# Starting the attention loop before the last tile's level sums, with the gate columns moved to its first steps

## The diff under test

The level products of tile 2 move into steps 0 and 1 of the loop, one pair of heads in each, and their sums on VectorE go between the first maxima and into the steps of blocks 0 and 1, one head at a time. The absorbed queries, which only the sample blocks (8 and 9) read, move to the end of step 4, and ScalarE's copies of them likewise. Gate columns 1 to 3 are made in steps 1-2, 3-4 and 6-7 instead of 12 to 17, each half a column (four products) ahead of the transposes, and ScalarE copies them out in the corresponding steps. The order of the banks follows. Nothing is computed that was not computed before.

```diff
--- before.py
+++ after.py
@@ -44,7 +44,8 @@
 
 CHUNK_PARTS = [(c, j) for c in range(len(CHUNKS)) for j in range(2)]
 SQUARES_AT = (5, 9, 13)
-GATE_AT = 12
+GATE_STEPS = (1, 3, 6)
+QUERIES_AT = 4
 
 MH, QL_R, KVL, NOPE, ROPE, MV = 8, 256, 128, 64, 32, 64
 MLA_SCALE = float((NOPE + ROPE) ** -0.5)
@@ -229,14 +230,15 @@
     u += [("att", 0, h) for h in range(GH)] + [("qh", h) for h in range(4)]
     u += [("att", 1, h) for h in range(GH)] + [("vh", t) for t in range(TILES)] + [("r", 0)]
     u += [("kh", g) for g in range(4)] + [("qh", h) for h in range(4, 8)]
-    u += [("att", 2, h) for h in range(GH)] + [("ql", b) for b in range(2)]
     n = len(attention_blocks())
     for i in range(n + 3):
         u += [("s", i)] if i < n else []
+        u += [("r", 1 + GATE_STEPS.index(i))] if i in GATE_STEPS else []
         u += [("pt", i - 2)] if 0 <= i - 2 < n else []
         u += [("ol", i - 3)] if 0 <= i - 3 < n else []
         u += [("o",) + CHUNK_PARTS[i], ("u",) + CHUNK_PARTS[i]] if i < len(CHUNK_PARTS) else []
-        u += [("r", 1 + (i - GATE_AT) // 2)] if i in range(GATE_AT, GATE_AT + 6, 2) else []
+        u += [("att", 2, 2 * i + b) for b in range(2)] if i < 2 else []
+        u += [("ql", b) for b in range(2)] if i == QUERIES_AT else []
     u += [("om",)]
     u += [("mo", 0, c) for c in range(2)] + [("ogT", 0)] + [("mo", 1, c) for c in range(2)]
     u += [("ogT", t) for t in (1, 2)] + [("mo", 2, c) for c in range(2)]
@@ -1079,9 +1081,9 @@
                 last.then_inc(banks.fill_sem(("kd", t)), 1)
             pe.wait_ge(lev_ready, 2 * LEVELS)
 
-            def level_products(t):
-
-                for j in range(2):
+            def level_products(t, pairs):
+
+                for j in pairs:
                     pair = [banks.open(pe, ("att", t, 2 * j + b)) for b in range(2)]
                     last = [None, None]
                     for v in range(LEVELS + 1):
@@ -1120,19 +1122,17 @@
                                      start=True, stop=True)
                 last.then_inc(banks.fill_sem(("u", c, j)), 1)
 
-            level_products(0)
+            level_products(0, range(2))
             for t in range(TILES):
                 banks.copied(pe, ("mT", t))
             pe.wait_ge(uq_in, 16 * UQ_PARTS)
             head_queries(range(0, 4))
-            level_products(1)
+            level_products(1, range(2))
             head_values()
             pe.wait_ge(w_in[3], 16)
             gate_product(0, range(8))
             head_keys()
             head_queries(range(4, 8))
-            level_products(2)
-            absorbed_queries()
             pe.wait_ge(zeroed, ZEROED)
             pe.wait_ge(state_in, 16 * GH)
             for t in range(TILES):
@@ -1200,15 +1200,19 @@
             for i in range(len(blocks) + 3):
                 if i < len(blocks):
                     scores(i)
+                for j, at in enumerate(GATE_STEPS):
+                    if i in (at, at + 1):
+                        gate_product(1 + j, range(4 * (i - at), 4 * (i - at) + 4))
                 if 0 <= i - 2 < len(blocks):
                     weights_to_keys(i - 2)
                 if i >= 3:
                     outputs(i - 3)
                 if i < len(CHUNK_PARTS):
                     chunk_out(*CHUNK_PARTS[i])
-                if i in range(GATE_AT, GATE_AT + 6):
-                    j, part = divmod(i - GATE_AT, 2)
-                    gate_product(1 + j, range(4 * part, 4 * part + 4))
+                if i < 2:
+                    level_products(2, (i,))
+                if i == QUERIES_AT:
+                    absorbed_queries()
 
             for m in range(len(blocks)):
                 banks.copied(pe, ("ol", m))
@@ -1510,9 +1514,12 @@
             for odd, hp in enumerate((slice(64, 128), slice(0, 64))):
                 act.activation(q_few_rot[hp, :].rearrange("p (h t) -> p h t", h=MH)[:, odd::2, :], q_h[hp, odd::2, SAMPLE0:], ACT.Copy)\
                    .then_inc(few_ready, 1)
-            for b in range(2):
-                copy(q_few.rearrange("p (h t) -> p h t", h=MH)[:, b::2, :], ("ql", b),
-                     lambda ps: ps[:, 0:4 * N_DEC].rearrange("p (h t) -> p h t", h=4))
+
+            def few_queries():
+                for b in range(2):
+                    copy(q_few.rearrange("p (h t) -> p h t", h=MH)[:, b::2, :], ("ql", b),
+                         lambda ps: ps[:, 0:4 * N_DEC].rearrange("p (h t) -> p h t", h=4))
+
             blocks = attention_blocks()
 
             def exp_block(m):
@@ -1535,6 +1542,8 @@
                 if m + 1 < len(blocks):
                     exp_block(m + 1)
                 chunk_copy(m + 1)
+                if m + 1 in GATE_STEPS:
+                    gate(1 + GATE_STEPS.index(m + 1))
                 ps = banks.full(act, ("pt", m))
                 if blocks[m][0] == "meta":
                     src, dst = ps[0:N_META, 0:2 * P], p_t[0:N_META, m % 2, 0:2, :]
@@ -1542,8 +1551,8 @@
                     n = len(key_tiles(blocks[m]))
                     src, dst = ps[:, 0:n * P], p_t[:, m % 2, 0:n, :]
                 act.activation(dst, src.rearrange("p (k n) -> p k n", n=P), ACT.Copy).then_inc(banks.empty_sem(("pt", m)), 1)
-                if m in range(GATE_AT, GATE_AT + 6, 2):
-                    gate(1 + (m - GATE_AT) // 2)
+                if m == QUERIES_AT - 1:
+                    few_queries()
             act.wait_ge(gss_ready, TILES)
             step(act.activation(grs[:, :], gss[:, :], ACT.Sqrt, scale=1.0 / GDV, bias=eps[:, 1:2]), grs_ready)
             for j in range(4):
@@ -1800,8 +1809,8 @@
                     ps = banks.full(dve, ("qh", h))
                     dve.tensor_tensor(q_h[:, h, :], ps[:, 0:T_COLS], turn, ALU.mult).then_inc(banks.empty_sem(("qh", h)), 1)
 
-            def sum_levels(t):
-                for h in range(GH):
+            def sum_levels(t, heads):
+                for h in heads:
                     name = ("att", t, h)
                     ps = banks.full(dve, name)
 
@@ -1829,11 +1838,10 @@
                     step.banked(ins, banks, name) if b else step(ins)
 
             dve.wait_ge(state_in, 16 * GH)
-            sum_levels(0)
+            sum_levels(0, range(GH))
             turn_queries(range(0, 4))
-            sum_levels(1)
+            sum_levels(1, range(GH))
             turn_queries(range(4, 8))
-            sum_levels(2)
 
             def square_sums(t):
                 for c, j in CHUNK_PARTS[4 * t:4 * t + 4]:
@@ -1883,13 +1891,17 @@
 
             maxima(0)
             update_state(*CHUNK_PARTS[0])
+            sum_levels(2, (0,))
             maxima(1)
+            sum_levels(2, (1,))
             for m in range(len(blocks)):
                 normalise(m)
                 if m + 2 < len(blocks):
                     maxima(m + 2)
                 if m + 1 < len(CHUNK_PARTS):
                     update_state(*CHUNK_PARTS[m + 1])
+                if m < 2:
+                    sum_levels(2, (2 + m,))
                 if m >= 2:
                     head_out(m - 2)
                 if m in SQUARES_AT:
```

## The program it belongs to

```python
def hybrid_mixer(x, ...):
    q, k, v, r, a, cq, ckv, kr = split(x @ w_in0)
    # gated linear attention: 4 heads of 64 x 128, in chunks of 64 tokens
    for each chunk:
        b = cumsum(log_gate)
        att = einsum('td,sd,tsd->ts', q, k, exp(where(causal, b_t - b_s, -inf)))
        o = (q * exp(b)) @ state + att @ v
        state = exp(b_last)[:, None] * state + (k * exp(b_last - b)).T @ v
    o_gla = rms_norm(o) * silu(r)
    # latent attention: 8 heads, block-causal over chunks of 64 tokens
    qh = rms_norm(cq) @ w_uq;  q_nope, q_rope = qh[:64], rope(qh[64:])
    q_lat = q_nope @ w_uk
    s = (q_lat @ k_lat.T + q_rope @ k_rope.T) * scale      # k_lat, k_rope: past rows and own rows
    o_mla = (softmax(masked s) @ k_lat) @ w_uv
    return concat(o_gla, o_mla) @ w_out0
```

## The kernel as it stood

| what | value |
|---|---|
| time, median of three runs | 1394.83 us (1394.47 to 1395.06) |
| the profiled execution | 1395.76 us, span 1394.0 us |
| TensorE (PE) busy | 1334.0 us, 96% |
| VectorE (DVE) busy | 607.7 us, 44% |
| ScalarE (ACT) busy | 343.2 us, 25% |
| GpSimd (POOL) busy | 46.2 us, 3% |
| chain that ended last | PE 93%, DVE 3%, ACT 2% |
| mean DMA rate | 313 GB/s |

### Its profile

How to read it: one execution, slowest core, us unless ns; L and a number is a source line. 1 busy time by engine, 2 the same in 40 slices (tenths; PEclk the granted TensorE clock), 3 DMA queues, 4 the chain that set the end, 5 groups by cost and what they waited for, 6 DMA issues and landing times.

```text
span 1394.0 us, 17816 instructions
## 1 busy us (share of the span) xinstructions
PE 1334.0 (96%) x6542; PEld 690.8 (50%) x6542; DVE 607.7 (44%) x1187; ACT 343.2 (25%) x689; POOL 46.2 (3%) x93
## 2 busy tenths in 40 slices
PE   6988989999999999999999789999999999999995
PEld 4566546555444444554444665444444554444442
DVE  0766356334343343434334774333334343333446
ACT  1633321222222222222212331222222222221213
POOL 6100101000000000000000100000000000000000
PEclk9998999999999999999999989999999999999998
DMA  9411028599989999998999724999899989998991
GB/s 280 120 48 77 16 90 333 199 386 388 385 366 409 383 376 376 392 387 345 421 389 403 267 91 154 366 388 391 341 414 383 390 359 411 388 388 357 398 398 53
DMA packets 72116, 435.71 MB, mean 313 GB/s; under 512 B 12915, under 2 KB 15075, under 8 KB 22016
## 3 DMA queue, kind: packets, MB, share of 16 engines
q1 hardware_dynamic: 69248, 428.13, 77.5%
q0 software_dynamic: 2816, 6.87, 1.6%
HBM read 433.23 MB, written 1.76 MB: 312 GB/s over the span
## 4 chain that ended last, share of the span: by engine, by line
PE 93%; DVE 3%; ACT 2%; issue 1%; DMA 1%; SPq 0%; DVEq 0%
PE bank L895 32%; PE bank L816 19%; PE bank L850 16%; PE bank L844 13%; PE bank L800 3%; PE bank L1232 2%; PE bank L905 1%; PE bank L1020 1%; PE bank L983 1%; DMA sb_x<-in_x_sample_dram 1%; PE bank L1011 0%; PE bank L1188 0%; DVE sb_ln_st L1706 0%; ACT sb_xt L1415 0%; DVE sb_x L1714 0%
## 5 line engine op out<-in xcount | busy, mean ns | idle before, releaser
L1629 DVE TENSOR_TENSOR sb_x<-sb_x,bank 128x512 f32<-128x512 f32 (+1 forms) x396 | 242.1, 679 | 103.1 <-PE bank L844 102.7
L850 PE MATMUL bank<-sb_wslot,sb_ht 128*64 128x512 f32 x1024 | 231.0, 593 | 0.0
L895 PE MATMUL bank<-sb_wslot,sb_xg_own 128*64 128x512 f32 x1024 | 226.5, 595 | 1.8 <-ACT sb_xg_own L1363 1.8
L895 PE MATMUL bank<-sb_wslot,sb_xt 128*64 128x512 f32 x1024 | 226.8, 595 | 0.0
L1652 DVE TENSOR_TENSOR sb_hh<-sb_sg,bank 128x256 f32<-128x256 f32 x64 | 27.0, 421 | 374.3 <-ACT sb_sg L1385 374.3
L1635 DVE SCALAR_TENSOR_TENSOR sb_yl<-bank,sb_gslot,sb_yh 128x512 fp32r<-128x512 f32 x128 | 96.1, 751 | 161.4 <-ACT sb_yh L1369 161.4
L1385 ACT ACTIVATE sb_sg<-bank 128x256 f32<-128x256 f32 x64 | 24.6, 384 | 552.3 <-PE bank L895 552.3
L844 PE MATMUL bank<-sb_yh,sb_place 128*128 128x512 f32 x396 | 159.4, 402 | 0.0
L844 PE MATMUL bank<-sb_yl,sb_place 128*128 128x512 f32 x396 | 156.6, 395 | 0.0
L850 PEld LDWEIGHTS bank<-sb_wslot,sb_ht 128*64 128x64 f32 x1024 | 72.8, 137 | 144.6 <-issue 140.6
L816 PE MATMUL bank<-sb_pick,sb_xh 128*128 128x512 f32 x384 | 142.9, 401 | 0.0
(11 more groups left out here) (311 smaller groups left out, 1040.8 us busy)
## 6 DMA issues: line engine op xcount, KB each, us to landing
sb_wslot<-in_moe_w_gate_dram SPq DMA_DIRECT2D x64, 2048.0 KB, 8.7
sb_wslot<-in_moe_w_up_dram SPq DMA_DIRECT2D x64, 2048.0 KB, 13.6
sb_wslot<-in_moe_w_down_dram SPq DMA_DIRECT2D x64, 2048.0 KB, 16.0
sb_w_in_hi<-in_w_in_dram SPq DMA_DIRECT2D x2, 2048.0 KB, 14.4
sb_w_in_lo<-in_w_out_dram SPq DMA_DIRECT2D x1, 4096.0 KB, 13.5
sb_w_in_lo<-in_w_in_dram SPq DMA_DIRECT2D x2, 1024.0 KB, 10.7
sb_ln_g<-in_ln_g_dram POOLq DMA_DIRECT2D x4, 512.0 KB, 4.8
sb_ln_b<-in_ln_b_dram POOLq DMA_DIRECT2D x4, 512.0 KB, 5.7
```

Of the source, the lines that this page charges most:

```text
L850: last = pe.matmul(y_b[c][64 * e:64 * e + 64, :], ht[:, k, 64 * e:64 * e + 64], w_down[u][:, e, k * D + c * 512:k * D + (c + 1) * 512], st ...
L895: last = pe.matmul(gu_b[64 * e:64 * e + 64, :], xgt[b][:, k, sl], w_gu[u][:, :, e, k * FE:(k + 1) * FE], start=k == 0, stop=k == DK_SLICES ...
L1629: dve.tensor_tensor(dst, dst, banks.tile[order[f]][0:rows, :], ALU.add).then_inc(s["added"], 1)
```

## Timing with the edit

Run time stayed within half a per cent, down by 0.32%.

The kernel after takes 1388.87 us (median of seven runs, 1388.61 to 1393.18) against 1394.83 us (median of seven, 1391.58 to 1395.46). The ratio of the two is 0.9968 with a 95% interval of 0.9958 to 0.9978, so between 3.1 and 5.9 us are gained by it; the medians lie 6.0 us apart. The profiled execution takes 1388.72 us, with a span of 1386.9 us. The forecast was a gain of 8.6 us, to 1386.2 us: the direction is right and the size is too large.

The account below looks back on a forecast made before the run. TensorE was taken to bound the stretch from 97.7 to 161 us, unevenly, with waits for VectorE and a low clock. 3.35 + 5.5 + 1.0 - 1.2 = 8.6 us gained, giving 1386.2 us, range 1383.0 to 1390.0.

Parts of the forecast that it names:

- the idle time (3.35 us): Between 97.73 and 106.44 us, TensorE's wait for VectorE's sums of the last tile's levels: 3.35 us would go.
- the low clock (5.5 us) of the first steps: Clock of 0.64 over 18.06 us behind the idle time would hold: at most 6.5 us gained, 5.5 counted.
- the earlier first maximum: At the loop's start, VectorE's first maximum, before at 104.11 us, would come 5.9 us earlier.
- 1 us more would go in the steps 8 to 11: In 124.5 to 137 us VectorE sets the pace; first sum of squares moves under gate columns, saving about 1 us.
- the late steps without their columns would give back 1.2 us: From 137 to 161 us, the 9.9 us left hardly covers VectorE's 8.93 busy us and hand-offs: 1.2 us lost.
- the prediction's worst case: Sparse late steps and output projection run partly at 1.2 GHz, some 12 us against 8.6 gained: 1398 us; slower chance 0.03.

Follow-up runs that it names:

- the four variants of it without added work: The kernel after with only sums spread (1392.12 us), only gate columns moved (1390.34), gate column 3 in steps 14-15 (1389.29), or third sum of squares behind loop (1389.05).

## Review

### Why the gain was real but smaller than forecast

What the change did. Before it, TensorE waited while VectorE summed the last tile's levels: it was busy 5.36 of 8.71 us. Behind that wait it ran at 1.2 GHz for about 13.5 us in one execution (a granted clock of 0.64 over the next 18.06 us) and 10 us in another (0.50 from 105 to 110 us). The change put 14.1 us of gate columns, which wait for nothing, into this place. The first stretch of the loop then held 14.1 us more work and became 4.9 us longer, at a clock of 1.00. From the last head query to the end of the first output products the stage went from 72.1 us (73.2 in a second execution) to 67.3, a gain of 4.8 to 5.9 us; the kernel's time fell by 4.5 us by the ratio 0.9968 (0.9958 to 0.9978), and by 6.0 between the medians. The forecast was 8.6 us.

Which half did it. The main cause of the gain is the gate columns. With only these moved, and all level sums ahead of the loop as before, the kernel's ratio was 0.9970 (0.9958 to 0.9981) and the stage took 66.7 us; TensorE was busy 9.74 of the first 10.01 us. With only the level sums spread and the columns in their old steps the ratio was 0.9985 (0.9972 to 0.9999) and the stage took 70.7 us. The second part adds nothing measurable to the first.

The steps of the prediction, one by one:

- That the idle time (3.35 us) and the low clock (5.5 us) of the first steps would go, together 8.9 us: right. The first stretch gave 26.9 + 14.1 - 31.8 = 9.2 us against the one execution of the kernel before, and 25.0 + 14.1 - 31.8 = 7.3 us against the other. The reason given was half right: it credited both the earlier first maximum and the columns, and the columns alone do it.
- That 1 us more would go in the steps 8 to 11, where VectorE sets the pace: no. From step 8 to step 14 the stretch went from 19.7 us less 4.7 us of columns to 14.8, a gain of 0.2 us. VectorE still set the pace: TensorE's idle time in it was 2.3 us, where it had been 2.4.
- That the late steps without their columns would give back 1.2 us: this is the step that failed, a term of the sum that was sized too small, because the sum put a low clock there at nothing. The steps from 14 on gave back 17.8 - 9.4 - 10.8 = -2.4 us, and the output products behind them, which the sum left out, another 2.2 us (7.7 to 9.9 us), 4.6 us in all. Most of it is the clock, which is at 1.2 GHz from about 148.8 to 159 us: TensorE is busy for 8.5 us in these steps, where the same work took 16.3 - 9.4 = 6.9 us before, so 1.6 + 2.2 = 3.8 us are slower products. Only 0.8 us is more idle time (2.3 us against 1.5). The third sum of squares, hidden under the columns before, takes part in both: it now holds TensorE up for 1.31 us, and with it moved behind the loop the clock fell later and these steps took 8.7 us instead of 10.8. With 13.8 us of additional products in the last steps the clock stayed at 1.00, the stretch with the output products took 7.7 us again, and the stage grew by only 6.1 us. That points to how thin TensorE's work is there as the reason for the fall. It is one execution, though, and the kernel before also held the clock there in one of two, so it is not shown beyond chance.
- That the prediction's worst case was a low clock behind the late steps, at some 12 us: the mechanism was there and the size was not. The low clock lasted about 10 us, reached 3.5 us into the output products, and cost the 3.8 us above, a third of that price.

What the prediction also got wrong is the base that it counted from. It took the kernel before, by one execution, as free of a low clock at the loop's end. In a second execution the same program had one: the last stretch took 10.7 us instead of 7.7. With the columns back in steps 12 to 17 and only the sums spread, the clock fell at the loop's end too (10.6 us). So the late fall also comes without the change. With all columns taken out of the late steps it came earlier and lasted about 10 us; with columns left in them, about 7 us. But about 7 us was also what it lasted with the third sum of squares moved behind the loop, so the columns are not all that sets it. How often it falls there in the kernel before, and so how much of the 4.6 us the change costs on the average, is open: against the second execution the last stretch even gained 0.8 us.

The Trainium skill, "TensorE: Matmul & The Clock Gate", section "A second HAM failure mode: psum-queue depth-cycling", describes a kernel in which TensorE idles briefly but often between groups of matmuls and so drops back and forth between its two clocks. The trace agrees in part: from step 14 on TensorE is busy 8.53 of 10.80 us, its longest gap is 1.31 us, and the clock falls within these steps. But the gaps are waits for VectorE, and the trace shows one fall and one return there, no going back and forth.

### What to carry to other kernels

When an engine waits for another one's chain, look first for independent work to put into the wait; here 14 us of products that had a place elsewhere were enough for all of the measured gain, and cutting the chain into pieces brought almost none on top of it. Ask what the moved work was covering where it stood: here it hid a 1.4 us sum on VectorE and kept TensorE busy. And price a clock effect from two executions, since one trace can miss a low stretch that the next one shows.

### What the runs showed that was not expected

- The same program falls to 1.2 GHz at a place in one execution and not in the other: the stretch with the first output products took 7.72 and 10.70 us in the kernel before, with the same 34 instructions.
- A clock that falls in thin work is paid for by the dense work behind it: the sixteen output products took 8.6 to 9.7 us instead of 7.06 in the kernel after, in the four variants of it without added work, and in one of two executions of the kernel before.
- With ten more results in a fixed round of eight banks, 3.6 us were lost some 70 us later, in a stage whose own code hadn't changed: the stretch up to the first expert took 23.0 us (236.92 to 259.92) instead of 19.4 us (229.13 to 248.50). About 2.0 us of it are a wait for VectorE's copies, and 1.6 us the slower products behind it, at a clock of 0.50 from 249 to 252 us. That the shifted banks cause the wait is likely and not shown.
